# One stage for the attention layer's inputs: keys, values, queries, rotations, row stores, prompt compression and gates

**Profiler page.** How to read it: one execution, slowest core, us unless ns; L and a number is a source line. 1 busy time by engine, 2 the same in 40 slices (tenths; PEclk the granted TensorE clock), 3 DMA queues, 4 the chain that set the end, 5 groups by cost and what they waited for, 6 DMA issues and landing times. The chain is left out here.

```text
span 2631.3 us, 44731 instructions
## 1 busy us (share of the span) xinstructions
PE 2152.0 (82%) x17491; PEld 1407.7 (53%) x17491; DVE 903.4 (34%) x1751; ACT 488.9 (19%) x1119; POOL 459.1 (17%) x530
## 2 busy tenths in 40 slices
PE   3899728997964999958858688889999996499994
PEld 2678628996653333326747455545555575233333
DVE  4654374442322122121221466534345213112123
ACT  1321001222001111100000155533334201011110
POOL 0143022220002233320000233300000000333321
PEclk7999969999785999978868699999999996699996
DMA  2398221000234799912132210065555726399952
GB/s 68 112 294 272 72 117 53 4 4 7 56 69 177 308 384 388 373 76 72 48 99 64 58 38 1 1 205 166 181 174 170 226 64 212 104 397 373 377 235 102
DMA packets 240414, 408.16 MB, mean 155 GB/s; under 512 B 56762, under 2 KB 194267, under 8 KB 214212
## 3 DMA queue, kind: packets, MB, share of 16 engines
q1 hardware_dynamic: 194292, 350.21, 37.4%
q0 software_dynamic: 38656, 50.83, 6.3%
q10 hardware_dynamic: 7264, 4.36, 0.6%
HBM read 499.60 MB, written 79.44 MB: 220 GB/s over the span
## 5 line engine op out<-in xcount | busy, mean ns | idle before, releaser
L1633 PE MATMUL banks<-slots,work 128*64 128x512 f32 x1536 | 343.3, 600 | 0.1
L402 PE MATMUL banks<-slots,work 128*128 128x260 f32 x1152 | 260.1, 390 | 5.0 <-DMA work<-in_w_kv 2.1
L2572 PE MATMUL banks<-slots 128*128 128x508 f32 x512 | 249.0, 601 | 8.7 <-ACT work L2672 7.4
L402 PEld LDWEIGHTS banks<-slots,work 128*128 128x128 f32 x1152 | 223.2, 194 | 41.5 <-issue 6.1
L1633 PEld LDWEIGHTS banks<-slots,work 128*64 128x64 f32 x1536 | 106.5, 138 | 203.1 <-issue 201.8
L979 PE MATMUL banks<-slots 64*64 64x64 f32 x5632 | 189.3, 223 | 21.9 <-POOL slots L1039 7.0
L979 PEld LDWEIGHTS banks<-slots 64*64 64x64 f32 x5632 | 185.6, 140 | 23.7 <-POOL slots L1039 11.0
L660 PE MATMUL banks<-slots,work 128*128 128x260 f32 x768 | 175.4, 387 | 4.9 <-DMA z_state<-in_consts 4.5
L1659 PE MATMUL banks<-slots,work 128*64 128x512 f32 x768 | 175.3, 598 | 3.6 <-DVE work L1711 3.6
L2643 DVE COPY slots<-banks 64x256 f32<-64x256 f32 x256 | 109.3, 427 | 168.3 <-PE banks L2477 164.0
L660 PEld LDWEIGHTS banks<-slots,work 128*128 128x128 f32 x768 | 145.6, 191 | 33.5 <-issue 5.7
(11 more groups left out here) (404 smaller groups left out, 2986.6 us busy)
## 6 DMA issues: line engine op xcount, KB each, us to landing
slots<-in_moe_wgate SPq DMA_DIRECT2D x64, 1024.0 KB, 14.4
slots<-in_moe_wup SPq DMA_DIRECT2D x64, 1024.0 KB, 16.5
slots<-in_moe_wdown SPq DMA_DIRECT2D x64, 1024.0 KB, 12.9
sample_cache_rows<-in_cache_kv POOLq DMA_DIRECT2D x128, 256.0 KB
slots<-in_cache_kv SPq DMA_DIRECT2D x256, 128.0 KB, 2.2
slots<-sample_cache_rows SPq DMA_DIRECT2D x32, 512.0 KB, 5.8
slots<-sample_cache_rows SPq DMA_DIRECT2D x64, 256.0 KB, 5.9
slots<-expert_result_rows SPq DMA_DIRECT2D x8, 1024.0 KB, 6.9
```

Source lines behind the costliest of these rows:

```text
L402: last = nc.tensor.matmul(c.pair[u][0:out_rows, s, :], ring[u][:, k, :], x[:, k, HALF * s:HALF * s + HALF], start=(k == 0), stop=(k == kt ...
L1633: last = mm(c.bank[v][SEAT * j:SEAT * j + SEAT, :], xt[v][:, k, SEAT * j:SEAT * j + SEAT], weights.gate_up_of[2 * s + j][:, k], start=(k = ...
L2572: last = mm(HIDDEN[:, 0:KVH * NCMP_S], s.w1[:, u // NB, j, :], s.xt[u % 2][:, :, j % 8, first:first + NCMP_S], start=(j == 0), stop=(j == 15))
```

**Old kernel.**

- median of 3 runs: 2630.5 us (2628.91 to 2630.66)
- the profiled execution's own time: 2632.92 us
- its span, first to last instruction: 2631.3 us
- TensorE busy, weight loads busy: 2152.0 us (82%), 1407.7 us (53%)
- VectorE, ScalarE, GpSimd busy: 903.4, 488.9, 459.1 us
- mean granted clock: 0.893
- the nine stages, by the trace: 1177.8 to 1498.8 us: 321.0 us

**Computes.**

```
kv   = (rmsnorm(h, ln_kv) @ w_kv)            # 6 streams of 4 heads x 64: 1536 columns
k_sel, k_win = rope(kv[:, :, 2]), rope(kv[:, :, 4])
new_rows = [kv0, kv1, k_sel, kv3];  new_win = [k_win, kv5]      # outputs
part = einsum(sub, w1b);  pre = part[0] + part[1] + (pe . w1 + b1)
kc, vc = gelu(pre) @ w2                       # for streams 0 and 1
xn   = rmsnorm(h, ln_mix[1]);  qg = xn @ w_qg
q    = qg[..., :1024];  gates = sigmoid(qg[..., 1024:])         # 48 gates
q_r  = rope(q)
```

**Modification.** The nine stages become two. `rms_norm` takes a list of (gain, output) pairs and writes two normed inputs from one root, "kv" to slot 1 and "mix1" to slot 9; SP loads the first two weight tiles, the rotation tables and the permutation while it runs (`ahead`). A new stage, `nsa_inputs`, does the rest as one stream of 20 tiles with a ring of two weight tiles and two PSUM pairs: first the four key tiles that are rotated, then the other key and value tiles, then the eight query tiles. The rotation of a tile, the row transposes, the compression and its bias stand between tiles. The row transposes have two banks (6 and 7) in place of eight. The row stores and the `prompt_keys` copies are issued by POOL. The gates are computed with the weights held and 260 columns moving (16 matmuls in place of 40), and are transposed after the sigmoid. `w1` is loaded once into the place where the sample attention reads it too. `warm_up` is not called here.

```diff
-def rms_norm(c, src, gain, dst, square):
+def rms_norm(c, src, outs, square, ahead=None):
...
+        if ahead:
+            block.sync(ahead)
...
-            for k in range(KT):
-                nc.vector.scalar_tensor_tensor(dst[:, k, :], src[:, k, :], c.vec(gain, k), rstd, ALU.mult, ALU.mult)
+            for gain, dst in outs:
+                for k in range(KT):
+                    nc.vector.scalar_tensor_tensor(dst[:, k, :], src[:, k, :], c.vec(gain, k), rstd, ALU.mult, ALU.mult)
...
-def rotate(c, name, src, dst, tiles):
...
-def kv_rows(c):
...
-def load_compression(c, sp, w1, w2, pe_rows, b1, done):
...
-def compress_prompt(c):
...
-def gates(c):
...
+    tiles = [(wide_kv, x_kv, kv, m) for m in (4, 5, 8, 9, 0, 1, 2, 3, 6, 7, 10, 11)]
+    tiles += [(wide_q, x_mix, q_plain, m) for m in range(KT)]
+    NKV = KVT
+    turns = [(kv, kv, m) for m in (4, 5, 8, 9)] + [(q_plain, q_rot, m) for m in range(KT)]
+    jobs = [(n, a) for n in range(TT + 1) for a in range(3)]
...
+    def load_tile(sp, t):
+        weight, _, _, m = tiles[t]
+        sp.dma_start(ring[t % 2], weight[:, :, P * m:P * m + P]).then_inc(tile_in[t % 2], 16)
+    def ahead(sp):
+        for t in range(2):
+            load_tile(sp, t)
+        for dst, name in ((cos, "cos"), (sin, "sin"), (swap, "swap")):
+            sp.dma_start(dst, io["consts"][:, CCOL[name][0]:CCOL[name][1]]).then_inc(tables_in, 16)
+    rms_norm(c, c.slot(0), [("kv", x_kv), ("mix1", x_mix)], c.slot(4), ahead)
+    with c.stage("nsa_inputs") as st:
...
+            sp.dma_start(gate_w, wide_q[:, :, D:D + NGATE]).then_inc(gate_w_in, 16)
...
+                sp.dma_start(w2[:, v, :], io["cmp_w2"][v]).then_inc(small_in, 16)
+                sp.dma_start(pe_rows[:, v, :], io["cmp_pe"][v].rearrange("(j a) d -> j (a d)", a=2)).then_inc(small_in, 16)
+                sp.dma_start(b1[:, v:v + 1], io["cmp_b1"][v].rearrange("(c a) -> c a", a=1)).then_inc(small_in, 16)
+            for t in range(2, len(tiles)):
+                sp.wait_ge(done, t - 1)
+                load_tile(sp, t)
+                if t == NKV + 1:
+                    for v in range(2):
+                        sp.dma_start(w1[:, v], io["cmp_w1"][v].rearrange("(j p) n -> p j n", p=P)).then_inc(w1_in, 16)
...
+            pool.wait_ge(rotated, 4)
+            for a, stream in ((0, 2), (1, 4)):
+                for q in range(2):
+                    for half in range(2):
+                        pool.dma_start(c.prompt_keys[HD * half:HD * half + HD, a, q:KVH:2, :],
+                                       kv[HD * q:HD * q + HD, 2 * stream:2 * stream + 2, 0:TP]).then_inc(stored, 16)
+            for n in range(TT):
+                pool.wait_ge(rows_moved, 3 * (n + 1))
+                pool.dma_start(io["o_prompt_rows"][0, P * n:P * n + P].rearrange("t s g d -> t (s g d)"),
+                               rows[:, n, 0:4 * RW]).then_inc(stored, 16)
+                pool.dma_start(io["o_prompt_win"][0, P * n:P * n + P].rearrange("t s g d -> t (s g d)"),
+                               rows[:, n, 4 * RW:KVW]).then_inc(stored, 16)
+            pool.wait_ge(rows_moved, len(jobs))
+            pool.dma_start(io["o_sample_rows"][:, 0].rearrange("b s g d -> b (s g d)"),
+                           rows[0:NB, TT, 0:4 * RW]).then_inc(stored, 16)
+            pool.dma_start(io["o_sample_win"][:, WIN - 1].rearrange("b s g d -> b (s g d)"),
+                           rows[0:NB, TT, 4 * RW:KVW]).then_inc(stored, 16)
+            pool.wait_ge(gates_ready, 1)
+            pool.dma_start(c.gate_rows, c.gate[0:NB, TT, :]).then_inc(gates_stored, 16)
+            pool.wait_ge(stored, 16 * (8 + 2 * TT + 2))
+            pool.wait_ge(gates_stored, 16)
...
+            def tile(t):
+                _, x, _, _ = tiles[t]
+                pe.wait_ge(tile_in[t % 2], 16 * (t // 2 + 1))
+                if t >= 2:
+                    pe.wait_ge(moved, t - 1)
+                for k in range(KT):
+                    for s in range(2):
+                        last = mm(c.pair[t % 2][:, s, :], ring[t % 2][:, k, :], x[:, k, span(s)], start=(k == 0),
+                                  stop=(k == KT - 1))
+                last.then_inc(done, 1)
+            def partner(x):
+                src, _, m = turns[x]
+                pe.wait_ge(moved, (x if x < 4 else NKV + x - 4) + 1)
+                if x >= 1:
+                    pe.wait_ge(swap_taken, x)
+                for s in range(2):
+                    last = mm(c.pair[2][:, s, :], swap, src[:, m, span(s)], start=True, stop=True)
+                last.then_inc(swapped, 1)
...
+                if x == 0:
+                    pe.wait_ge(moved, NKV)
+                    pe.wait_ge(rotated, 4)
+                if x >= 2:
+                    pe.wait_ge(rows_moved, x - 1)
+                for k in range(4):
+                    last = tr(c.bank[6 + x % 2][0:m, P * k:P * k + P], kv[:, 4 * a + k, P * n:P * n + m], c.ident)
+                last.then_inc(rows_in, 1)
...
+            pe.wait_ge(tables_in, 48)
+            for t in range(len(tiles)):
+                tile(t)
+                if 1 <= t <= 4:
+                    partner(t - 1)
+                if NKV + 1 <= t:
+                    partner(4 + t - NKV - 1)
+                if NKV <= t < NKV + TT + 1:
+                    for x in range(3):
+                        turn_rows(3 * (t - NKV) + x)
+                if t == NKV + 5:
+                    turn_encoding()
+                if t == NKV + 6:
+                    bias()
+                if t == NKV + 7:
+                    compress(0)
+                    compress(1)
+            partner(4 + KT - 1)
+            pe.wait_ge(moved, len(tiles))
+            pe.wait_ge(gate_w_in, 16)
+            for k in range(KT):
+                for s in range(2):
+                    last = mm(c.pair[0][0:NGATE, s, :], gate_w[:, k, :], x_mix[:, k, span(s)], start=(k == 0),
+                              stop=(k == KT - 1))
+            last.then_inc(gates_in, 1)
+            pe.wait_ge(hidden, 2)
+            mm(c.bank[2][0:HD, 0:KVH * NCMP_P], w2[:, 0, :], G[0], start=True, stop=True)
+            for g in range(KVH):
+                last = mm(c.bank[3][0:NCMP_P, HD * g:HD * g + HD], G[1][:, g, :], w2[:, 1, :], start=True, stop=True)
+            last.then_inc(outputs_in, 1)
+            pe.wait_ge(gates_out, 1)
+            for n in range(TT + 1):
+                m = P if n < TT else NB
+                last = tr(c.bank[6][0:m, NGATE * n:NGATE * n + NGATE], gates_t[:, P * n:P * n + m],
+                          c.ident[0:NGATE, 0:NGATE])
+            last.then_inc(gates_turned, 1)
...
+            for t in range(len(tiles)):
+                _, _, dst, m = tiles[t]
+                act.wait_ge(done, t + 1)
+                nc.scalar.activation(halves(dst[:, m, :]), c.pair[t % 2], ACT.Copy).then_inc(moved, 1)
+            for v in range(2):
+                act.wait_ge(hidden_in, v + 1)
+                nc.scalar.activation(G[v], c.bank[6 + v][:, 0:KVH * NCMP_P].rearrange("p (g n) -> p g n", g=KVH),
+                                     ACT.Gelu_apprx_tanh, bias=c.cmp_bias[:, v:v + 1]).then_inc(hidden, 1)
+            act.wait_ge(gates_in, 1)
+            nc.scalar.activation(halves(gates_t), c.pair[0][0:NGATE], ACT.Sigmoid).then_inc(gates_out, 1)
...
+            def turn(x):
+                src, dst, m = turns[x]
+                part = parts[x % 2]
+                dve.wait_ge(swapped, x + 1)
+                tt(halves(part), c.pair[2], halves(sin), ALU.mult).then_inc(swap_taken, 1)
+                tt(dst[:, m, :], src[:, m, :], cos, ALU.mult)
+                dve.drain()
+                tt(dst[:, m, :], dst[:, m, :], part, ALU.add).then_inc(rotated, 1)
...
+            for x in range(4):
+                turn(x)
+            dve.wait_ge(moved, 8)
+            by_parity(copy, XT, kv[:, 0:4, 0:TP], regrouped)
+            dve.wait_ge(moved, NKV)
+            dve.drain()
+            copy(c.kv_sample, kv[:, :, TP:NT])
+            for n in range(TT + 1):
+                if n >= 1:
+                    turn(3 + n)
+                for a in range(3):
+                    take_rows(3 * n + a)
+            turn(8)
+            dve.wait_ge(pe_in, 1)
+            copy(pe_cols, c.bank[6][:, 0:32].rearrange("p (a j) -> p a j", a=2)).then_inc(pe_out, 1)
+            turn(9)
+            dve.wait_ge(bias_in, 1)
+            tt(c.cmp_bias, c.bank[7][:, 0:2], b1, ALU.add).then_inc(bias_out, 1)
+            turn(10)
+            turn(11)
+            dve.drain()
+            for a, src in enumerate((q_plain, q_rot)):
...
+            dve.wait_ge(outputs_in, 1)
+            for h in range(2):
+                nc.vector.tensor_scalar(c.cmp_keys[HD * h:HD * h + HD, :, 32 * h:32 * h + NCMP_P],
+                                        c.bank[2][0:HD, 0:KVH * NCMP_P].rearrange("p (g n) -> p g n", g=KVH),
+                                        SCALE, None, ALU.mult)
+            for r in range(4):
```

(20 more changed lines are left out.)

273 lines of the change are left out of this document (82 added, 191 removed).

**After the run.** Faster: a run takes 3.1% less time than it did.

The median is 2549.3 us (2542.5 to 2554.7, 4 runs) against 2630.6 before (2628.9 to 2636.5, 4 runs): a ratio of 0.9686, 95% interval 0.9657 to 0.9714. The profiled execution took 2551.2 us, with a span of 2549.5. A second set of runs of the same kernel gave 2548.3 (2540.7 to 2554.4) and 0.9687 (0.9672 to 0.9702). So the change is worth 81 us; I had said 89, or 2541 us. That is inside the stated range of 2532 to 2555, but outside the 2537 to 2546 that I had called the forecast with a chance of 0.54.

A forecast was written before the change was run, and what follows sets the result against it. The prediction saw TensorE busy 82% overall but idling at stage ends, with its clock falling, in nine stages of 321.0 us. Its terms summed to 231.6 us, 89.4 less, giving 2541 us, range 2532 to 2555.

The forecast's parts named there:

- Norm 27.7: Start of the stretch: norm of 22.2 us plus 5.45 for the second output, with first loads hidden under it.
- Tile 0, 10.2: First tile of the new stage: starts on a cold clock, 10.2 us, bounds 7.0 warm and 14.0 all cold.
- Tiles with partners, 8.2 each: Tiles 1 to 4: each tile with its small rotation product takes 8.2 us, 32.8 in all.
- Tiles 5 to 11, 49.0 and nothing for transfers: Seven plain tiles at 7.0 us each, 49.0 us, with no wait for weight loads.
- The rival: Tile loads fall behind at the key copies or `w1`: 5 to 10 us more, 2546 to 2551 us; chance 0.14.
- Tiles 13 to 16, 46.4: Four tiles at 11.6 us each, TensorE waiting for VectorE's rotation and first row copy before the third row group.
- a rival for four to seven tiles: Clock falls from tile 13 on and behind the bias: 3.5 us per cold tile, 2551 to 2562 us; chance 0.12.
- Bias and tile 19, 14.7 + 14.7 + 4.0 = 33.4: Tile 18 with bias 14.7 us, tile 19 with compression 14.7, clock falling near the bias's end 4.0 (bounds 0 and 8).
- Gates, 7.1: Gates near the stage's end: 16 matmuls of 260 columns take 7.1 us in place of a stage of 21.4.
- The end, 6.7: From the gates' matmuls to the next stage: last product, VectorE's outputs, gate copies and POOL's DMA, 6.7 us.
- Outside the stretch, 0: Rest of the kernel outside the changed stages: no time gained or lost.
- My rival: Gain given back in the attention, which starts cold and meets the same traffic: at most 5 us, 2546 us; chance 0.03.

The follow-up runs named there:

- two_norms: Changed kernel with the two norms as two separate stages again: 2565.6 us, ratio 0.9750 to the kernel before.
- warm_tail: Changed kernel with 70 TensorE matmuls on constants added behind the norm's sums: 2551.0 us, one execution.
- keys_and_gate: Changed kernel with POOL's 8 key copies issued one for each of tiles 5 to 12, and the sample gates' DMA issued by SP: 2545.8 us, one execution.
- rows_first: Changed kernel with VectorE taking the three row groups ahead of the rotation, not behind it: 2546.2 us, ratio 0.9684 to the kernel before.
- bias_row: Changed kernel with the bias computed with its vector as weights and 128 columns of w1 moving, then turned by two small products: 2547.7 us.
- no_bias: Changed kernel with 60 of the 64 one-column bias instructions left out, so the bias is wrong: 2543.9 us, one run.
- mix_in_stage: Changed kernel with the second normed input written by VectorE at the head of the new stage, not in the norm: 2544.0 us, ratio 0.9686 to before.
- wait_rotation: Changed kernel with TensorE waiting after each partner product until VectorE has finished that rotation: 2576.5 us, ratio 0.9793 to the kernel before.

**Why the prediction was right, step by step.**

- **The whole.** 89.4 us were forecast, and 81 came. The stretch itself gave 321.0 - 233.9 = 87.1. The missing 8 us are 2.3 in the stretch and some 6 outside it. The mechanism was right: one stream bound by TensorE, waiting where I said for the reason I said. That the stretch came out so near 231.6 is in part luck, since steps that were too dear (2.7 us in the first profile) stand against steps that were too cheap (5.7). And of the things that I had said would show it wrong two came, a DMA wait in front of tile 7 and a clock of 0.50 in tile 15; both were small. The largest miss is what I costed at nothing, the time outside the stretch, and its cause stays open.
- **Norm 27.7**: 27.0, and two_norms shows what it is made of.
- **Tile 0, 10.2**: 9.9, without a warm-up just ahead, where the kernel before had 10.5 with one. warm_tail shows that it is the clock, and that matmuls in the norm's idle time keep it up.
- **Tiles with partners, 8.2 each**: 7.9. Taken from layer 0, whose small product is another one. 1.4 us too dear over the first four.
- **Tiles 5 to 11, 49.0 and nothing for transfers**: 51.3. This term was mis-sized: I took POOL's copies at one for each 1.13 us as no load on the ring, by the earlier trace rows. The key copies were issued in one burst, 8 in 4.88 us, one for each 0.61, and held tile 7 up by 1.9 us. keys_and_gate removes it; whether they would have done no harm at 1.13 was not tried. The rival had the right mechanism and 5 to 10 us; at `w1` no tile waited.
- **Tiles 13 to 16, 46.4**: 46.9, with waits of 1.90 us. rows_first shows the cause. The warm period is 11.3 and not 11.6 (the terms that I named give 3.3 behind 8.2, not 3.4, with the first two row groups under the rotation), and one of the four was cold in each base profile, which I had as a rival for four to seven tiles: 1.7 us, not 14 to 25.
- **Bias and tile 19, 14.7 + 14.7 + 4.0 = 33.4**: 35.1 in the first profile and 33.4 in the second. That the second agrees to the tenth is chance: by the difference to bias_row the clock cost 4.8 and 3.1 us, where I had 4.0, and the bias and the compression take 7.15 and 7.30 us warm (bias_row, changed kernel), where I had 6.4 each. The mechanism is shown by bias_row and no_bias; mix_in_stage, rows_first and warm_tail had 1.6 us more than the first.
- **Gates, 7.1**: 7.0. ScalarE's table load for the sigmoid stood under TensorE's work and held nothing up.
- **The end, 6.7**: 7.7. Most of it is POOL's DMA: 3.7 us from issue to the next stage, where I had 0.5 + 2.1 + 0.3 = 2.9. It landed sooner than that, after 1.6; what I had at nothing is POOL's drain of 1.6 us behind it.
- **Outside the stretch, 0**: some 6. Behind the sample attention both profiles of the kernel before have 520.1 and 520.2 us, the twelve with the new stage 522.3 to 528.4, on the mean 525.0. In layer 0, ahead of the change, there are 1177.8 and 1176.7 against 1178.6 on the mean of twelve (1175.2 to 1181.2). before_again (the kernel before, 2629.1 us) was run for this:

> The kernel before once more, for a second profile of the parts that the change does not touch. Behind the sample attention the one profile of before has 520.1 us, and the five profiles of kernels with the new stage have 522 to 528. Theory A (this is where TensorE's clock happens to stand, in either kernel): a second profile of before lies anywhere in 520 to 528 there. Rival (the change costs some 5 us in the later stages): it lies at 520 again.

It lies at 520 again, which speaks for the rival, at 5 us. Its stretch is 321.0 us again. The attention between the two took 612.4 and 609.5 us before and 610.0 to 614.0, on the mean 612.0, in the twelve; so little or nothing was lost there. The 5 us behind the attention show best in the first tile of the output projection (`nsa_wo`), from its first matmul to VectorE's addition. These rows of the changed kernel and of the kernel before show TensorE's last product of the attention, the warm-up, and that addition:

```profile
2026.80 0.42 PE L2666 MATMUL banks<-base_constants,slots 128*64 128x128 f32 x1 [1.95 <-DVE slots L2844]
...
2028.15 3.33 PE L254 MATMUL banks<-base_constants 128*128 128x128 f32 x14 [0.93 <-PEq L246]
...
2042.39 0.70 DVE L440 TENSOR_TENSOR slots<-slots,banks 128x520 f32 x1 [14.68 <-PE banks L405]
```

```profile
2111.20 0.30 PE L2629 MATMUL banks<-base_constants,slots 128*64 128x128 f32 x1 [1.97 <-DVE slots L2807]
...
2112.44 3.05 PE L254 MATMUL banks<-base_constants 128*128 128x128 f32 x14 [0.94 <-PEq L246]
...
2123.99 0.70 DVE L437 TENSOR_TENSOR slots<-slots,banks 128x520 f32 x1 [12.00 <-PE banks L402]
```

From the projection's first matmul (2032.64 and 2116.56) to the addition it is 9.75 against 7.43. It is 7.43 in both profiles of before and in mix_in_stage, and 9.3 to 10.4 in the other eleven. The last product takes 0.30 us before and 0.42 after, so TensorE was slower there already, ahead of the warm-up. But the two don't go together in every kernel: mix_in_stage has 0.42 and 7.43, wait_rotation 0.30 and 9.82. The tile accounts for 2 to 3 of the 5 us; the rest lies further behind and was not taken apart. The work in these stages is the same. What sets the clock's state there I can't say; no run tried to move it. It stays open whether the change causes it or two profiles of before are too few. My rival had the gain given back in the attention, at up to 5 us and a chance of 0.03. A loss of that size showed, but not in that place, so the rival's mechanism is not what was seen.

The gain by its parts, from the same numbers: one norm in place of two, 15.6 us; rotations under matmuls, up to 27 by wait_rotation, with the clock that falls when they don't. The rest, some 44, was not taken apart; it holds transfers that are asked for ahead, the row copies and the bias between tiles, the gates (14.8 us to the next stage, where their stage took 21.4), and matmuls at 2.4 GHz that had been at 1.2: the stretch's granted clock went from 0.80 to 0.91.

**What to carry to other kernels.**

Where a chain of short stages leaves every engine idle in turn, fuse them around the longest stream, and then read each engine's text for what stands ahead of a result that another waits for: a rotation ahead of row copies cost 1.5 us four times, and a cold tile. Look for matmuls with one moving column, for DMA bursts beside a short ring, and for work ahead of a stage's end that its first users need only later; their steps shrank by 3 to 6, 2 and 5 us here. A saving of 2 to 5 us can vanish in one execution, where the clock's cold stretches are worth 1.7 us and more each: read such an edit in its step, and prove it in a sum of several.

**What the runs showed of the hardware.**

- 64 matmul instructions with one moving column kept TensorE busy and its clock fell all the same: after 5 us of them at 1.00 it was 0.50 for 9.1 us; with 128 columns moving, one-column weights and as many instructions it stayed at 1.00, and tile 19 ran in 7.28 us and not 10.19.
- Where a stage ends on a small DMA to memory, POOL cost 3.7 us from issue to the next stage, SP 1.6. 1.6 of the difference is POOL's drain at the stage's end, which came after the landing; ahead of the end it took 1.53 us and cost nothing (keys_and_gate).
- POOL issued the plain copies at 0.61 us each, where the page copies of layer 0 came every 1.13.
- Executions of the fused kernel spread over 12 to 14 us (0.5%), those of the kernel before over up to 13; the profiles of the fused one differ in which tiles met a low clock, by 1.7 us each, and by up to 6 us in parts that no edit touched.
